# Attention scores as stacked full-array fp32r products, with half of the normalization on ScalarE

### What is the reference?

```python
def sink_attend(q, k, v, dist, valid, sinks, table):
    s = jnp.einsum('...qhgd,...khd->...hgqk', q, k).astype(jnp.float32) * (1.0 / math.sqrt(HEAD_DIM))
    s = s + rel_bias(dist, table)
    s = jnp.where(valid, s, NEG_INF)
    sk = sinks.astype(jnp.float32).reshape(N_KV_HEADS, GROUP, 1, 1)
    m = jnp.maximum(jnp.max(s, axis=-1, keepdims=True), sk)
    p = jnp.exp(s - m)
    p = p / (jnp.sum(p, axis=-1, keepdims=True) + jnp.exp(sk - m))
    o = jnp.einsum('...hgqk,...khd->...qhgd', p, v.astype(jnp.float32))
    return o.astype(q.dtype)
...
    xn = rmsnorm(x, g_pre)
    q, gate = jnp.split(xn @ w_qg, 2, axis=-1)
    ...
    y = o.reshape(B, T, ATT_WIDTH) * jax.nn.silu(gate)
    return x + rmsnorm(y @ w_out, g_post)
```

### What does the change do?

The scores become fp32r products over all 128 partitions. For each head of the pair a tile (`qa`, `qb`) holds the queries' high part in one half of the partitions and their low part in the other; `keh` and `kel` hold the high and the low part of the current key head, each in both halves. Two products, with `keh` and with `kel`, are summed for each head. The queries are split for two blocks at a time, into a ring of four blocks, two blocks ahead of their use: the high parts by ScalarE, the low parts by VectorE. The second head's probabilities are normalized by ScalarE after VectorE has normalized the first head's. `keh` and `kel` lie where `raw` lies; the weights of the second layer, but for the first chunk, are loaded straight into the low half of `wsp`, once TensorE has used that slot, and scaled and split in place. The first weights of the output projection are loaded once the last sample scores are through.

```diff
     wsp = sb("wsp", [P, NQ, 2, QK, P], F32R)
+    z = ExitStack()
+    keh = sb("keh", [P, SEQ], F32R, where=z)
+    kel = sb("kel", [P, SEQ], F32R, where=z)
+    z.close()
     raw = sb("raw", [P, NQ, QK, P])
...
-    k2 = sb("k2", [P, NT], where=z)
     vn = sb("vn", [P, NBLK, 2, 2, HD], F32R, where=z)
     q = sb("q", [P, 2, NT], where=z)
+    qa = sb("qa", [P, 4 * BLK], F32R, where=z)
+    qb = sb("qb", [P, 4 * BLK], F32R, where=z)
...
-                chunk(w, off, b + c * NQ)
+                for n in range(NQ):
+                    sp.wait_ge(S["w_used"], i * 40 + (c * NQ + n - NQ + Q_B + 1 + CREDIT))
+                    sp.dma_start(wland[:, n, :, :], w[:, n * QK:(n + 1) * QK, bass.ds(off, P)]).then_inc(RAW[n], 16)
...
+        sp.wait_ge(S["smp_pe"], 4 * (B_ITERS - 1) + 2)
         first_chunks(w_ob, W_O2, slice(0, NQ))
...
             pe.wait_ge(S["s_read"], n + 1)
-            if b == 0:
-                pe.wait_ge(S["psum_read"], i * NBC + Q_CHUNK[j] + C_B + 3)
-            e, lo = j // 2, max(b - 1, 0) * BLK
-            for hf in range(2):
-                keys, r = (k1 if hf == e else k2), slice(hf * HD, hf * HD + HD)
-                op = pe.matmul(ps[:, bank + hf, (BLK if b == 0 else 0):2 * BLK], q[r, j % 2, b * BLK:(b + 1) * BLK],
-                               keys[r, lo:(b + 1) * BLK], start=True, stop=True)
+            if b % 2 == 0:
+                pe.wait_ge(S["q_lo"], i * 16 + (j * 4 + b // 2 + 1))
+            if b == 0 and j in (0, 2):
+                pe.wait_ge(S["ke_lo"], i * 2 + (j // 2 + 1))
+            lo, ring = max(b - 1, 0) * BLK, slice(b % 4 * BLK, b % 4 * BLK + BLK)
+            for hf, queries in enumerate((qa, qb)):
+                for n, ke in enumerate((keh, kel)):
+                    op = pe.matmul(ps[:, bank + hf, (BLK if b == 0 else 0):2 * BLK], queries[:, ring], ke[:, lo:(b + 1) * BLK],
+                                   start=(n == 0), stop=(n == 1))
             op.then_inc(S["s_done"], 1)
 
         def turn(i, j, b):
             n = i * 32 + j * NBLK + b
-            pe.wait_ge(S["p_ready"], n + 1)
+            pe.wait_ge(S["p_ready2"], n + 1)
...
         def keys_values(i):
-            act.wait_ge(S["psum_read"], i * NBC + C_B + 3)
-            act.activation(k2[0:HD, :], k1[HD:P, :], ACT.Copy)
-            act.activation(k2[HD:P, :], k1[0:HD, :], ACT.Copy)
...
+        def key_high(i, e):
+
+            if e == 0:
+                act.wait_ge(S["psum_read"], i * NBC + C_B + 3)
+                act.wait_ge(S["w_split"], W_B + NQ + CREDIT)
+            else:
+                hold(act, S["s_done"], i * 32 + 16)
+            for half in range(2):
+                op = act.activation(keh[half * HD:half * HD + HD, :], k1[e * HD:e * HD + HD, 0:SEQ], ACT.Copy)
+            op.then_inc(S["ke_hi"], 1)
+
+        def query_high(i, j, p):
+
+            cols, ring = slice(p * 256, p * 256 + 256), slice(p % 2 * 256, p % 2 * 256 + 256)
+            scored = i * 32 + j * NBLK + 2 * p - 2
+            if p == 0:
+                act.wait_ge(S["q_head"], i * 4 + (j + 1))
+            if p == 1:
+                act.wait_ge(S["psum_read"], i * NBC + Q_CHUNK[j] + C_B + 3)
+            if scored > 0:
+                act.wait_ge(S["s_done"], scored)
+            act.activation(qa[0:HD, ring], q[0:HD, j % 2, cols], ACT.Copy)
+            act.activation(qb[HD:P, ring], q[HD:P, j % 2, cols], ACT.Copy).then_inc(S["q_hi"], 1)
...
+        def normal(i, j, b):
+            n = i * 32 + j * NBLK + b
+            act.wait_ge(S["p_ready"], n + 1)
+            s = pp[:, b % 2, 1, (BLK if b == 0 else 0):2 * BLK]
+            act.activation(s, s, ACT.Copy, scale=mx[:, 5, 1:2]).then_inc(S["p_ready2"], 1)
...
-            todo = [(16, 0, lambda: keys_values(i))]
+            todo = [(9, 0, lambda: key_high(i, 0)), (16, 0, lambda: keys_values(i)), (41, 0, lambda: key_high(i, 1))]
+            for j in range(4):
+                for p in range(4):
+                    todo.append((ATT_AT[j] * 8 + max(p * 2 - 2, 0), 1.5 + 0.1 * p if p else 0.05, lambda j=j, p=p: query_high(i, j, p)))
...
                     todo.append((at + b, 2, lambda j=j, b=b: exps(i, j, b)))
+                    todo.append((at + b + 1, 0.1, lambda j=j, b=b: normal(i, j, b)))
...
             own.link(dve.reciprocal(mx[:, 5, :], mx[:, 5, :]))
-            for hf in range(2):
-                s = pp[:, b % 2, hf, lo:2 * BLK]
-                op = dve.tensor_scalar(s, s, mx[:, 5, hf:hf + 1], None, ALU.mult)
-            op.then_inc(S["p_ready"], 1)
+            s = pp[:, b % 2, 0, lo:2 * BLK]
+            dve.tensor_scalar(s, s, mx[:, 5, 0:1], None, ALU.mult).then_inc(S["p_ready"], 1)
...
+        def key_low(i, e):
+
+            dve.wait_ge(S["ke_hi"], i * 2 + (e + 1))
+            rows_e = slice(e * HD, e * HD + HD)
+            for half in range(2):
+                op = dve.tensor_tensor(kel[half * HD:half * HD + HD, :], k1[rows_e, 0:SEQ], keh[rows_e, :].bitcast(F32), ALU.subtract)
+            op.then_inc(S["ke_lo"], 1)
+
+        def query_low(i, j, p):
+
+            cols, ring = slice(p * 256, p * 256 + 256), slice(p % 2 * 256, p % 2 * 256 + 256)
+            dve.wait_ge(S["q_hi"], i * 16 + (j * 4 + p + 1))
+            dve.tensor_tensor(qa[HD:P, ring], q[0:HD, j % 2, cols], qa[0:HD, ring].bitcast(F32), ALU.subtract)
+            dve.tensor_tensor(qb[0:HD, ring], q[HD:P, j % 2, cols], qb[HD:P, ring].bitcast(F32), ALU.subtract).then_inc(S["q_lo"], 1)
...
                 dve.wait_ge(S["psum_read"], cc + 3)
+                query_low(i, j, 0)
...
+            todo += [(10, 0, lambda: key_low(i, 0)), (42, 0, lambda: key_low(i, 1))]
+            todo += [(ATT_AT[j] * 8 + max(p * 2 - 2, 0), 4, lambda j=j, p=p: query_low(i, j, p)) for j in range(4) for p in (1, 2, 3)]
```

More of the change, by code:

```diff
@@ L97, in program @@
     land = xsp[:, :, :, :].bitcast(F32)
+    z = ExitStack()
+    wland = sb("wland", [P, NQ, 2, QK, P], where=z)[:, :, 1]
+    z.close()
     wsp = sb("wsp", [P, NQ, 2, QK, P], F32R)
+    z = ExitStack()
+    keh = sb("keh", [P, SEQ], F32R, where=z)
+    kel = sb("kel", [P, SEQ], F32R, where=z)
+    z.close()
     raw = sb("raw", [P, NQ, QK, P])
@@ L161, in program @@
     kcv = k1[:, 0:SEQ].rearrange("p (b n) -> p b n", n=P)
-    kst = k2[:, 0:SEQ].rearrange("p (b n) -> p b n", n=P)
+    kst = raw[:, 0:2].rearrange("p a b c -> p (a b) c")
     sp_, spT = kvo[0:HD, 0, :], kvo[:, 1, 0:HD]
@@ L179, in program @@
         "land_in2 land_in3 stage_hi stage_used x1_ready x1_scaled x1_back x1_sum x1_sq x1_out0 x1_out1 x1_out2 x1_out3 "
-        "oc_ready oc_turned oc_sb state_out s_done s_read negm p_exp p_ready p_turned pt_ready o_done o_read b_in0 "
+        "oc_ready oc_turned oc_sb state_out s_done s_read negm p_exp p_ready p_ready2 p_turned pt_ready o_done o_read b_in0 "
         "b_in1 v_turned v_hi v_lo kv_ready pt_lo o_low kv_out yb_out0 yb_out1 fin_ready fin_turned fin_sb fin_out0 "
-        "fin_out1 ys_out smp_k_in smp_v_in smp_b_in smp_q smp_pe smp_act smp_dve ones_ready b_used w_hi2 x1_hi x1_lo x1_acc").split()}
+        "fin_out1 ys_out smp_k_in smp_v_in smp_b_in smp_q smp_pe smp_act smp_dve ones_ready b_used w_hi2 x1_hi x1_lo x1_acc ke_hi ke_lo q_head q_hi q_lo").split()}
     LAND = [S[f"land_in{i}"] for i in range(NQ)]
@@ L352, in group @@
         def group(i, first):
-            b = i * 40 + W_B
             for c, (what, j) in enumerate(B_CHUNKS):
@@ L494, in group @@
                 for j in range(NQ):
-                    split(j, i * NBC + c + 1 + loads[j], i * 40 + c * NQ + j - NQ + Q_B, i * 40 + c * NQ + j + 1 + W_O1B,
-                          R_GKV if c < 2 else R_BPRE, j * QK, gained=i * 40 + c * NQ + j + 1)
-        with pool.Fori(0, B_ITERS) as i:
+                    n = i * 40 + (c * NQ + j + 1)
+                    hold(pool, RAW[j], (i * NBC + (c + 1 + loads[j])) * 16)
+                    hi, lo, w = wsp[:, j, 0], wsp[:, j, 1], wland[:, j]
+                    for k in range(QK):
+                        row = R_GKV if c < 2 else R_BPRE
+                        op = pool.tensor_scalar(w[:, k], w[:, k], prm[:, j * QK + k, row:row + 1], 1.0, ALU.mult, ALU.mult)
+                    op.then_inc(S["w_gained"], 1)
+                    hold(pool, S["w_gained"], n)
+                    for k in range(QK):
+                        op = pool.tensor_scalar(hi[:, k], w[:, k], 1.0, 1.0, ALU.mult, ALU.mult)
+                    op.then_inc(S["w_hi"], 1)
+                    hold(pool, S["w_hi"], n + W_O1B)
+                    pool.tensor_tensor(lo, w, hi.bitcast(F32), ALU.subtract).then_inc(S["w_split"], 1)
+        for j in range(NQ):
+            split(j, loads[j] + 1, j - NQ + Q_B, j + 1 + W_O1B, R_GKV, j * QK, gained=j + 1)
+        group(0, range(1, NBC))
+        with pool.Fori(1, B_ITERS) as i:
             group(i, range(NBC))
@@ L1409, in _, with evac @@
         own.link(dve.memset(u[:, 0:4], 0.0))
-        def evac(c, dst, which, scale=None, last=None, cols=A_COLS):
```

(6 more changed lines are left out.)

### What does the profiler show before the change?

The page is one execution under the profiler, slowest core; times in us unless marked ns, Lnnn a source line. Parts: engine busy times, 40 slices in busy tenths (PEclk is TensorE's granted clock), DMA queues, the critical chain, the costliest instruction groups (busy, mean ns, idle before and its releaser), DMA issues.

```text
span 2835.6 us, 50763 instructions
## 1 busy us (share of the span) xinstructions
PE 2776.1 (98%) x17620; PEld 2679.4 (94%) x17620; DVE 1236.4 (44%) x2799; ACT 927.3 (33%) x2337; POOL 1428.7 (50%) x2133
## 2 busy tenths in 40 slices
PE   7999999999999999999999999999999999999997
PEld 7999999999998999989899989998999899899996
DVE  5455354445337002663645174516541654500244
ACT  5435424433533113541422042304220432311343
POOL 3354345435437555566455645564556454455552
PEclk9999999999999999999999999999999999999997
DMA  5322122122124336872112111211121113333686
GB/s 179 108 77 70 59 78 78 42 76 78 59 81 159 99 98 192 265 234 61 50 46 68 51 38 53 65 55 40 51 61 59 38 46 109 125 98 99 197 257 211
DMA packets 370347, 277.17 MB, mean 98 GB/s; under 512 B 14441, under 2 KB 345514, under 8 KB 369066
## 3 DMA queue, kind: packets, MB, share of 16 engines
q1 hardware_dynamic: 310236, 185.37, 21.9%
q10 hardware_dynamic: 59942, 89.65, 9.3%
HBM read 217.19 MB, written 62.10 MB: 98 GB/s over the span
## 4 chain that ended last, share of the span: by engine, by line
PE 90%; DVE 4%; DMA 2%; ACT 1%; issue 1%; POOL 1%; ACTq 0%; POOLq 0%; DVEq 0%; SPq 0%
PE ps L565 55%; PE ps L666 21%; PE ps L604 3%; PE ps L736 3%; PE ps L762 2%; PE ps L749 2%; PE ps L652 2%; DVE xsp L1443 1%; PE ps L538 1%; DMA raw<-in_a_w_out 1%; DMA out_y_prompt<-stg 1%; DMA xp<-in_state_h 0%; ACT pt L1197 0%; DVE q L1677 0%; PE ps L851 0%
## 5 line engine op out<-in xcount | busy, mean ns | idle before, releaser
L565 PE MATMUL ps<-xsp,wsp 128*128 128x344 f32 (+2 forms) x10080 | 1642.3, 321 | 0.0
L565 PEld LDWEIGHTS ps<-xsp,wsp 128*128 128x128 f32 x10080 | 1586.0, 188 | 39.9 <-issue 37.8
L666 PE MATMUL ps<-xsp,wsp 128*128 128x320 f32 (+1 forms) x4032 | 647.7, 322 | 3.4 <-POOL wsp L484 3.3
L666 PEld LDWEIGHTS ps<-xsp,wsp 128*128 128x128 f32 x4032 | 640.8, 188 | 5.6 <-POOL wsp L484 3.4
L426 POOL CAST wsp<-raw 128x512 fp32r<-128x512 f32 x268 | 219.3, 818 | 627.3 <-PE ps L565 330.9
L431 POOL TENSOR_SCALAR raw<-raw,prm 128x128 f32<-128x128 f32 x640 | 235.0, 385 | 473.1 <-PE ps L565 447.6
L428 POOL TENSOR_TENSOR wsp<-raw,wsp 128x512 fp32r<-128x512 f32 x268 | 404.9, 1511 | 48.6 <-POOL wsp L426 48.6
L1542 DVE TENSOR_TENSOR acc<-acc,stg 128x640 f32<-128x640 f32 (+1 forms) x64 | 73.3, 1145 | 516.5 <-ACT stg L1079 257.8
L484 POOL TENSOR_TENSOR wsp<-raw,wsp 128x512 fp32r<-128x512 f32 x128 | 171.2, 1348 | 131.5 <-ACT wsp L1048 130.8
L930 ACT ACTIVATE raw<-raw,prm 128x128 f32<-128x128 f32 x496 | 153.4, 389 | 242.5 <-DMA raw<-in_a_w_in 141.2
L438 POOL TENSOR_TENSOR wsp<-raw,wsp 128x512 fp32r<-128x512 f32 x160 | 209.9, 1312 | 29.3 <-POOL wsp L435 29.3
(11 more groups left out here) (210 smaller groups left out, 2427.8 us busy)
## 6 DMA issues: line engine op xcount, KB each, us to landing
raw<-in_a_w_in SPq DMA_DIRECT2D x128, 256.0 KB, 2.8
raw<-in_a_w_out SPq DMA_DIRECT2D x128, 256.0 KB, 2.8
raw<-in_b_w_qg SPq DMA_DIRECT2D x128, 256.0 KB, 2.8
raw<-in_b_w_out SPq DMA_DIRECT2D x128, 256.0 KB, 2.7
o_t<-stg ACTq DMA_DIRECT2D x32, 320.0 KB, 2.3
xsp<-o_t ACTq DMA_DIRECT2D x16, 640.0 KB, 5.1
xsp<-x_t ACTq DMA_DIRECT2D x16, 640.0 KB, 7.0
x_t<-rc ACTq DMA_DIRECT2D x8, 1032.0 KB, 4.3
```

Source lines behind the costliest of these rows:

```text
L565: return pe.matmul(ps[:, b0 + g, 0:w], wsp[:, slots[j], wh, k, :], xsp[:, kk, xh, at:at + w], start=(j == 0 and k == 0 and n == 0), stop=( ...
L666: op = pe.matmul(ps[:, b0 + g, 0:w], wsp[:, j, wh, k, :], xsp[:, j * QK + k, xh, at:at + w], start=(j == 0 and k == 0 and n == 0), stop=(j ...
```

### How fast was the old version?

| what | before |
|---|---|
| time, median of 3 runs | 2839.41 us (2838.73 to 2840.5) |
| profiled execution | 2837.41 us, span 2835.6 us |
| granted clock of TensorE, mean | 0.988 |
| busy: TensorE products / weight loads | 2776.1 us (98%) / 2679.4 us (94%) |
| busy: VectorE / ScalarE / GpSimd | 1236.4 (44%) / 927.3 (33%) / 1428.7 us (50%) |
| share of the chain that ended last: TensorE / VectorE / ScalarE | 90% / 4% / 1% |

### Faster or slower?

The kernel now needs 4.7% more time.

The changed kernel takes 2973.44 us (median; 2965.73 to 2979.2) against 2839.47 us before: 1.047 times as long, with a 95% interval of 1.0445 to 1.0495, or 134.0 us more.

What follows compares the result with a forecast made beforehand. The prediction took a VectorE and ScalarE ring of 5.29 us a block to bind, 0.71 over 4.58: 91 us over 128 blocks, less 20 to 25 given back, about 68 us more, so 2908 us, range 2860 to 2932.

Steps and rivals of the forecast that it cites:

- the ring: In attention, VectorE and ScalarE steps from low parts through the second head's normalization to the next low parts bind; 0.87 slower.
- the ring's length: Per attention block: 3.42 to the normalization, 0.35 and 0.45 for the heads, 1.07 to next low parts; 5.29 us.
- head start of each stretch of attention: At each of twelve stretches of attention, a head start gives back some 20 to 25 us in all of 91.
- the query and key splits fit into waits of the ring: In attention, splitting queries and keys into high and low parts fits into engines' waiting time; no cost was added.
- the scores: On TensorE, four score products take about 0.48 us instead of 0.63, saving 0.15 us a block, 19 us over 128.
- the switch to half of the array: On TensorE, going from transposes to half-array score products may cost something; without it the score saving would be more, unsized.
- late weights: Weights landing only after TensorE has left their slot cost a few us at the two ends of the stage.

### Why was the prediction wrong?

The main cause of the 134.0 us is the order of work on ScalarE: the normalization of the second head stands ahead of reading the mix (the value product) and of copying the transposed probabilities of older blocks. Moving it behind them, with the same work on every engine, took the kernel from 2973.44 to 2861.66 us. The other 22.7 us are an order too: the low parts of the queries stood on VectorE ahead of the sum that TensorE's next mix waits for; with these moved as well the kernel took 2838.93 us, the time of the kernel before. The prediction had the direction and the ring, but 68 us where 134.0 were measured; it put what the query splits do inside the ring at nothing.

- **Right: the ring.** The prediction said that the new place of the normalization closes a ring over VectorE and ScalarE (low parts of the probabilities, softmax, normalization, reading the mix, copying the probabilities, and the next low parts, each waiting for the one ahead of it) which takes the pace from TensorE (idle on TensorE for the sum of the mix: 5.8 us before, 125.1 after), and that it makes the kernel slower. The kernel before with that one part took 2919.89 us.
- **Mis-sized: the ring's length.** It was put at 5.29 us, 0.71 over the old block of 4.58. That part alone measured 5.38 us, 0.80 over. The normalization on ScalarE held the next instruction back 0.53 us (2056.57 to 2057.10), where 0.45 had been estimated. 128 times 0.80 is 102 us; 81.3 were measured, so some 21 us were given back, by subtraction, and the prediction's 20 to 25 fit. But it laid them to a head start of each stretch of attention, and the trace does not: in the kernel with that part alone the first interval between low parts in a chunk grew from 3.99 to 5.16 us on the mean of 16 chunks, by more than 0.80, while the last two went from 5.78 to 5.67 and from 3.44 to 3.63. The size was right by luck.
- **Wrong, the step that failed: "the query and key splits fit into waits of the ring".** The 0.88 us of low parts do fit between two steps of VectorE, but they stand ahead of another step in that gap, the sum of the mix, and TensorE waits for that one (1.92 us in one block of the changed kernel). Leaving out the splits of the second to fourth pair of blocks took the changed kernel to 2953.01 us, 20.4 less. Moving the low parts alone behind that sum, with the normalization already moved, gave 22.7. The prediction followed one ring and did not look at who waits for what else is in its gaps.
- **Missing: the boundaries between attention chunks.** The first split of each head pair stands between taking the queries out of PSUM and the sum of the mix. With both orders mended TensorE still waited 27.3 us there and elsewhere for that sum, 2.87 us at the first boundary.
- **Missing: VectorE's waits for GpSimd inside the ring.** With the later splits left out the kernel was still 33.1 us above the kernel before with the normalization alone (2953.01 against 2919.89 us). In 16 of its 80 intervals between the low parts of the blocks 0 to 5 of a chunk an instruction of VectorE runs over 0.4 us too long and ends with a GpSimd subtraction of the weights; these intervals took 6.16 us on the mean, the other 64 took 5.41. With the normalization alone none of the 80 has such an instruction, and they took 5.33. By these means the 16 cost about 12 us. One of them, 6.24 us long:

```profile
2421.96 0.69 DVE L1742 TENSOR_TENSOR ptl<-ps,pt 128x512 fp32r<-128x512 f32 x1 [1.61 <-ACT pt L1251]
...
2423.12 1.27 POOL L518 TENSOR_TENSOR wsp<-wland,wsp 128x512 fp32r<-128x512 f32 x1 [0.18 <-POOL wsp L515]
...
2423.38 1.02 DVE L1715 SCALAR_TENSOR_TENSOR mx<-mx,nsk 128x2 f32<-128x2 f32 x1
...
2428.20 0.69 DVE L1742 TENSOR_TENSOR ptl<-ps,pt 128x512 fp32r<-128x512 f32 x1 [1.60 <-ACT pt L1251]
```

  The two kernels load and split the weights at different moments, but no run put the old way back alone, so that this is why is not shown.
- **Right in direction, and hidden: the scores.** The prediction had 0.15 us a block for the products themselves, and more if the switch to half of the array costs something. The products took 0.56 us (2056.07 to 2056.63) where 0.48 had been estimated, and so save 0.07. The switch gave the rest: where nothing waits a block takes 4.22 us, 0.36 less; 0.18 of that lies in the transposes (0.53 us ahead of half-array products, 0.35 ahead of full-array ones) and some 0.11, by subtraction, behind the scores. Under the ring none of it shows, because TensorE only waits longer.
- **Half right: late weights "cost a few us at the two ends of the stage".** At the start they cost nothing: TensorE is busy 50.00 us of the stretch from 1280 to 1330 us before and after. At the end 7 us: from the last sample products to the end of the span it was 417.4 us before (2418.22 to 2835.6) and is 424.4 after (2552.66 to 2977.1). The loads of the first output weights, and of the `y` tiles that stand behind them in the queue, now wait for the sample scores; the first products of the output projection waited 0.21 us before and 6.86 now:

```profile
2420.35 5.47 PE L652 MATMUL ps<-xsp,wsp 128*128 128x320 f32 x24 [0.21 <-DVE xsp L1795]
```

```profile
2561.46 5.28 PE L677 MATMUL ps<-xsp,wsp 128*128 128x320 f32 x24 [6.86 <-DVE xsp L1871]
```

The normalization's place cost 81.3 us alone in the kernel before and 111.8 us in the changed one. A ring of about 5.4 us stands against blocks of 4.58 us in the first and, once it is open, of 4.22 in the second, so it hides more there: without the later splits the same move took the kernel from 2953.01 to 2835.75 us, 117.3 less.

Still open: of the 33.1 us named above, about 12 lie in the waits for GpSimd and some 7 at the end of the stage; some 8 more, by the trace, between a group's first attention chunk and its second (the interval between low parts there took 8.62 us against 6.55 on the mean of the four groups). The rest was not taken apart, and no run isolated any of these. The lower clock (below) is not seen to matter there: in the changed kernel 21 of the 80 intervals overlap by over 0.5 us with a stretch at the lower level and took 5.79 us on the mean, the others 5.75.

### What carries over to other kernels?

When engines work through lists in order, a step that is handed to an idle engine is paid for by what stands behind it in that engine's list: follow the ring of waits round once, with the handovers, and compare it with the block of the engine that sets the pace. Here the same 0.5 us of ScalarE's work cost 112 us more ahead of two older steps than behind them. Then look at every other step in the gaps of that ring, and ask who waits for it: here work in a gap delayed TensorE when it stood ahead of the step that TensorE waits for (2861.66 us), and far less when it stood behind it (2838.93).

### What did the runs show of the hardware?

**A change of array height costs time.** Four transposes ahead of scores on half of the array took 0.53 us (1973.35 to 1973.88), ahead of scores on the full array 0.35 (2055.72 to 2056.07). The Trainium skill, "TensorEngine Tiling (Array Packing)", section Key Properties, says that a change of tiling mode drains TensorE; the traces agree, with 0.18 us here for the change from the whole array to half of it. The operand type is plain fp32 on both sides of that change.

**VectorE stood behind GpSimd.** In the kernel with the later splits left out, an operation on two columns, which takes 0.16 us on the median, took 1.02 (2423.38 to 2424.40), up to the end of a GpSimd subtraction that had begun before it (2423.12 to 2424.39; the lines stand above). In the stage from 1300 us on, instructions on VectorE that ran over 0.4 us beyond the median of their kind numbered 15 before (up to 2420 us; 12.9 us beyond it in all) and 38 after (up to 2560 us; 36.2 us). The Trainium skill, "SBUF — State Buffer", section Who interferes with whom, says that an instruction of VectorE with two SBUF inputs contends with one of GpSimd that reads SBUF, and that the order of issue decides who blocks. Both hold of the two instructions above, and the trace agrees. Their number alone says little about the time: with the normalization moved behind the copy 39 of them (33.5 us) stand in the stage, and the kernel was 111.8 us faster.

**TensorE's clock fell after idle time.** The windows of the changed kernel (us; busy time and count of TensorE, weight loads, VectorE, ScalarE and GpSimd; granted clock; DMA share and GB/s), and the TensorE timeline in them:

```profile
2030.00:2035.00 5.00, 4.76 (x33) 4.50 (x32) 2.95 (x11) 2.24 (x8) 3.33 (x8) 1.00 0.00 0
2035.00:2040.00 5.00, 2.46 (x17) 2.19 (x16) 3.52 (x14) 3.01 (x10) 0.95 (x3) 0.92 0.19 56
2040.00:2045.00 5.00, 5.00 (x28) 4.82 (x27) 3.48 (x11) 1.78 (x6) 2.84 (x7) 0.74 0.00 0
```

```profile
2032.86 3.00 PE L590 MATMUL ps<-xsp,wsp 128*128 128x320 f32 x18
2038.40 0.35 PE L789 MATMUL ps<-pt,vn 128*128 128x256 f32 x1 [2.54 <-DVE q L1735]
...
2039.96 4.19 PE L590 MATMUL ps<-xsp,wsp 128*128 128x320 f32 x18
```

Behind a wait of 2.54 us the granted clock was 0.74 on the mean of 5 us, between its levels of 1.2 and 2.4 GHz, and 18 products took 4.19 us in place of 3.00. From 1300 to 2400 us the mean was 1.00 before and 0.97 after. In the kernel before with the normalization alone it was 1.00.
